# First 16 gathered sums of a token tile as diagonal products on TensorE, and the second tile's gelu and index transposes placed earlier

### What does this kernel compute?

```python
def block(args):                      # one tile of 128 tokens
    hx, ei, gi = args                 # hidden rows, 128 expert indices and gates per token
    u_sel = expert_u[ei]              # (128, 128, 2048)
    act = jax.nn.gelu(jnp.einsum("tkd,td->tk", u_sel, hx), approximate=False) * gi
    return jnp.einsum("tk,tkd->td", act, expert_v[ei])
...
x = x + gt2 * peer_ffn(h, ...)
return rms_norm(x, final_g)
```

### What does the change do?

Sixteen products with diagonal matrices replace the first 16 upper sums of tile 0: for j in 0 to 15, ScalarE makes `diag[j]` (identity times weight j of tile 0) between the one-hot groups of tile 0, and TensorE multiplies it with the gathered rows into `vsum[0][1]`. The products 0 and 1 come before the transposition of tile 1's weights, 2 and 3 behind it, and 4 to 15 behind every second one-hot group. `diag` lies in `H`, so the `v_lo` stream starts after product 15. VectorE's one-hots of tile 1 run in one piece. Gather j of the first eight `v_hi` gathers waits for the last `peer_u` dot of slot j, not for all dots. The very last dot goes from GpSimd and ScalarE to VectorE. VectorE makes seven dots of tile 1 ahead of the weights of tile 0. For tile 1 the index transposes, their copy, two half groups of one-hots and the gelu of 112 of 128 dots stand ahead of the last dots in ScalarE's order.

```diff
         def pooled(t, b):
-            return t == 1 or b >= PM0
+            return t == 1 and b < 15 or t == 0 and b >= PM0
-        USED_U = used_after(1, 15, 6)
+        USED_U = used_after(1, 15, 7)
+        NPV = 16
+        diag = [H[:, j * P:(j + 1) * P] for j in range(NPV)]
...
             sp.wait_ge(S["used"], NW + USED_U)
-            sp.wait_ge(S["pm_used"], pm_count(1, 15) + 1)
+            sp.wait_ge(S["pm_used"], pm_count(1, 14) + 1)
             for i1 in range(NK):
-                if i1 >= 4:
-                    sp.wait_ge(S["vs_used"], i1 - 3)
+                sp.wait_ge(S["vs_used"], NPV + max(0, i1 - 3))
                 sp.dma_start(vstream[i1 % 4], v_lo[i1, :, :]).then_inc(w_slot[i1 % 4], 16)
...
-                    elif ps == 2 and j == 0:
-                        multiply(1, 15)
-                    if ps == 2 and j < NW:
-                        pool.wait_ge(S["used"], NW + USED_U)
-                        pool.wait_ge(S["pm_sum"], pm_count(1, 15) + 1)
-                    elif ps >= 2:
-                        pool.wait_ge(S["used"], NW + USED_U + NSEL * (ps - 2) + j + 1 - NW)
+                    elif ps == 2 and j < NW:
+                        pool.wait_ge(S["sm_in"], NT)
+                        pool.wait_ge(S["pm_sum"], pm_count(1, 14) + 1)
+                        pool.wait_ge(S["used"], NW + used_after(1, 15, j))
+                    elif ps == 2 and j < NW + NPV:
+                        pool.wait_ge(S["vs_used"], j + 1 - NW)
+                    else:
+                        pool.wait_ge(S["used"], USED_U + NSEL * (ps - 2) + j + 1 - NPV)
...
+            def pv_sum(j0, j1):
+                for j in range(j0, j1):
+                    pe.wait_ge(g_slot[j % NW], 16 * (2 * 16 + j // NW + 1))
+                    for i in range(2):
+                        last = mm(vsum[0][1][:, i * 512:(i + 1) * 512], diag[j], vslot[j % NW][:, i * 512:(i + 1) * 512],
+                                  start=(j == 0), stop=(j == NPV - 1))
+                    last.then_inc(S["vs_used"], 1)
             for g in range(2 * 32):
                 t, k0 = g // 32, 4 * (g % 32)
                 if k0 == 0:
+                    pe.wait_ge(S["idx1_ready"], 8) if t else pe.wait_ge(S["dots_done"], 1)
+                    tr(PS[:, 2, 0:P], isel[:, t, 0, :], ident)
+                    tr(PS[:, 2, P:2 * P], isel[:, t, 1, :], ident).then_inc(S["selT_ps"], 1)
+                    if t == 1:
+                        pe.wait_ge(S["diag_ready"], NPV)
+                        pe.wait_ge(S["used"], NW + USED_U)
+                        pv_sum(0, 2)
                     pe.wait_ge(S["sel_ready"], t + 1)
-                    tr(PS[:, 2, 0:P], isel[:, t, 0, :], ident)
-                    tr(PS[:, 2, P:2 * P], isel[:, t, 1, :], ident)
-                    tr(PS[:, 2, 2 * P:3 * P], dots[:, t, :], ident).then_inc(S["selT_ps"], 1)
+                    tr(PS[:, 3, 0:P], dots[:, t, :], ident).then_inc(S["selT_ps"], 1)
+                    if t == 1:
+                        pv_sum(2, 4)
...
+                if t == 1 and g % 2 == 0 and 4 + (g - 32) // 2 < NPV:
+                    pv_sum(4 + (g - 32) // 2, 5 + (g - 32) // 2)
...
+            act.wait_ge(S["dots_done"], 1)
+            act.wait_ge(S["pm_sum"], pm_count(0, 15) + 1)
+            gelu(0, 0, NSEL)
+            index_out(0)
+            weight_out(0)
+            for g in range(32):
+                one_hot_both(g)
+                if g > 0:
                     wt_out(g - 1)
+                if 8 <= g < 8 + NPV:
+                    act_(diag[g - 8], ident, ACT.Copy, scale=dots[:, 0, g - 8:g - 7]).then_inc(S["diag_ready"], 1)
+                if g % 2 == 1 and g < 28:
                     product_sum(1, g // 2)
                     if g == 25:
                         gate_exp(1)
+            wt_out(31)
+            index_out(1)
+            one_hot_half(32)
+            one_hot_half(33)
+            act.wait_ge(S["used"], NW + used_after(1, 13, 6))
+            act.wait_ge(S["pm_sum"], pm_count(1, 13) + 1)
+            gelu(1, 0, 14 * NW)
+            product_sum(1, 14)
+            act.wait_ge(S["dots_done"], 2)
+            act.wait_ge(S["pm_sum"], pm_count(1, 14) + 1)
+            gelu(1, 14 * NW, NSEL)
+            weight_out(1)
+            for g in range(34, 64):
+                wt_out(g - 2)
+                one_hot_half(g)
+            wt_out(62)
             wt_out(63)
...
             dots_to(120, 128)
-            weights(0)
+            dots_end(0)
+            dots_to(128, 136)
+            weights(0, 0, NSEL, 1)
...
-            dots_to(248, 256)
-            weights(1)
-            dve.wait_ge(S["selT_sb"], 2)
-            one_hots(0, 11)
-            sums(0, 0, 1)
-            one_hots(11, 22)
-            sums(0, 1, 2)
-            one_hots(22, 32)
+            dots_to(248, 252)
+            weights(1, 0, 14 * NW, 2)
+            dots_to(252, 256)
+            dots_end(1)
+            own.post(v.memset(vsum[1][1], 0.0))
+            weights(1, 14 * NW, NSEL, 3)
+            dve.wait_ge(S["selT_sb"], 4)
+            one_hots(0, 32)
+            dve.wait_ge(S["vs_used"], NPV)
             sums(0, 2, 16)
```

More of the change, by code:

```diff
@@ L167, in build @@
             x2_done x2_sumsq x2_std h2_done h2T_ps h2T_sb q00_ps o0_ps q_done0 q_done1 qT_ps0 qT_ps1 qT_sb0 qT_sb1 sc_ps0 sc_ps1 sc_used sc1_sb sm_in sm_exp
-            idx0_ready idx1_ready h_ps pm_used pm_sum dots_done act_ready sel_ready selT_ps selT_sb oh_act oh_dve wt_ps wt_sb vs_used used x_out out_sumsq out_var out_std out_ready stored""".split()
+            idx0_ready idx1_ready h_ps pm_used pm_sum dots_done act_ready sel_ready diag_ready selT_ps selT_sb oh_act oh_dve wt_ps wt_sb vs_used used x_out out_sumsq out_var out_std out_ready stored""".split()
         S = {n: sem(n) for n in names}
@@ L1000, in wt_out, with index_out, weight_out, one_hot_both @@
                     .then_inc(S["wt_sb"], 1)
[L1001 to L1014, removed]
+            def index_out(t):
+                act.wait_ge(S["selT_ps"], 2 * t + 1)
+                act_(SELT[:, 0:2, :].rearrange("p w s -> p (w s)"), PS[:, 2, 0:2 * P], ACT.Copy).then_inc(S["selT_sb"], 1)
+                act.wait_ge(S["selT_sb"], 2 * t + 1)
+            def weight_out(t):
+                act.wait_ge(S["selT_ps"], 2 * t + 2)
+                act_(wT, PS[:, 3, 0:P], ACT.Copy).then_inc(S["selT_sb"], 1)
+                act.wait_ge(S["selT_sb"], 2 * t + 2)
+            def one_hot_both(g):
+                k0 = 4 * g
                 if g >= 2:
@@ L1017, in _ @@
                 rl = RL[:, g % 2, :, :, :]
-                own_k = range(4) if t == 0 else range(2)
-                for k in own_k:
+                for k in range(4):
                     steps.post(act_(rl[:, 0, k, :], col("iota"), ACT.Abs, scale=-1.0, bias=idx2T[:, k0 + k:k0 + k + 1]))
-                    if t == 0:
-                        steps.post(act_(rl[:, 1, k, :], col("iota"), ACT.Abs, scale=-1.0, bias=idx1T[:, k0 + k:k0 + k + 1]))
+                    steps.post(act_(rl[:, 1, k, :], col("iota"), ACT.Abs, scale=-1.0, bias=idx1T[:, k0 + k:k0 + k + 1]))
@@ L1023, in _ @@
                 steps.wait()
[L1024 to L1031, removed]
@@ L1032, in _, with one_hot_half @@
-                last.then_inc(S["oh_act"], 1)
-                if k0 > 0:
+                steps(act_(rl.rearrange("p w k n -> p (w k n)"), rl.rearrange("p w k n -> p (w k n)"), ACT.Relu,
+                           scale=-1.0, bias=1.0))
+                for k in range(4):
+                    last = act_(rl[:, 1, k, :], rl[:, 1, k, :], ACT.Copy, scale=wT[:, k0 + k:k0 + k + 1])
+                last.then_inc(S["oh_act"], 1)
+            def one_hot_half(g):
+                k0 = 4 * (g % 32)
+                act.wait_ge(S["wt_ps"], g - 1)
+                rl = RL[:, g % 2, :, :, :]
+                for k in range(2):
+                    steps.post(act_(rl[:, 0, k, :], col("iota"), ACT.Abs, scale=-1.0, bias=idx2T[:, k0 + k:k0 + k + 1]))
+                steps.wait()
+                half = rl[:, 0, 0:2, :].rearrange("p k n -> p (k n)")
+                act_(half, half, ACT.Relu, scale=-1.0, bias=1.0).then_inc(S["oh_act"], 1)
@@ L1034, in _, with gelu @@
+            def gelu(t, a, b):
+                act_(dots[:, t, a:b], dots[:, t, a:b], ACT.Gelu).then_inc(S["act_ready"], 1)
+            act.wait_ge(S["dots_done"], 1)
[6 more added lines that the diff above has]
+                if g > 0:
                     wt_out(g - 1)
-                if t == 0 and g % 2 == 1 and g < 28:
+                if 8 <= g < 8 + NPV:
+                    act_(diag[g - 8], ident, ACT.Copy, scale=dots[:, 0, g - 8:g - 7]).then_inc(S["diag_ready"], 1)
+                if g % 2 == 1 and g < 28:
@@ L1412, in dots_to @@
                     dve.wait_ge(g_slot[sl], 16 * (16 * t + blk + 1))
-                    v.scalar_tensor_tensor(uslot[sl], uslot[sl], 1.0, hrow[t] if pooled(t, blk) else h3[:, t, :], ALU.mult,
```

(24 more changed lines are left out.)

### What does the profiler show before the change?

One profiled execution on the slowest core, in us unless ns is written; L12 is line 12 of the kernel. 1 busy time (PEld: TensorE's weight loads), 2 busy tenths in 40 slices (PEclk: granted clock), 3 DMA queues, 4 the chain that ended last, 5 costly groups with the idle time before them and its releaser, 6 DMA issues.

```text
span 2101.9 us, 14887 instructions
## 1 busy us (share of the span) xinstructions
PE 1394.4 (66%) x4982; PEld 813.1 (39%) x4982; DVE 1507.7 (72%) x1830; ACT 429.5 (20%) x893; POOL 677.2 (32%) x606
## 2 busy tenths in 40 slices
PE   2899997989999998960000011122246999999991
PEld 2444544489887444430000011112234444444440
DVE  5745678776562227599999899999878665666667
ACT  2000111412121010010010255665754000000000
POOL 0001110000000004236465546566433444444442
PEclk8999997989998999985555555555569999999996
DMA  9999992033213828989899989999954999999996
GB/s 398 421 389 398 406 401 121 1 111 126 75 61 159 343 101 326 422 362 383 321 406 422 418 337 385 409 422 411 421 205 167 414 413 414 412 413 413 413 413 243
DMA packets 122020, 676.55 MB, mean 322 GB/s; under 512 B 13568, under 2 KB 13888, under 8 KB 65248
## 3 DMA queue, kind: packets, MB, share of 16 engines
q0 software_dynamic: 82944, 469.80, 55.9%
q1 hardware_dynamic: 38912, 205.84, 24.4%
q10 hardware_dynamic: 96, 0.03, 0.0%
HBM read 673.49 MB, written 2.13 MB: 321 GB/s over the span
## 4 chain that ended last, share of the span: by engine, by line
DMA 34%; DVE 33%; PE 21%; issue 8%; ACT 2%; POOL 2%; DVEq 0%; SPq 0%; POOLq 0%; ACTq 0%
DVE RING L1413 17%; DMA RING<-in_peer_u,RING 10%; DMA PT<-in_v_hi,RING 9%; DMA ACC<-in_v_hi,RING 8%; PE PS L644 5%; DVE PS L1419 4%; PE PS L384 4%; DMA RING<-in_ada_q 4%; DMA RING<-in_ada_w 2%; PE PS L634 2%; PE PS L627 2%; PE PS L605 1%; POOL PT L345 1%; DVE RING L1277 1%; PE PS L425 1%
## 5 line engine op out<-in xcount | busy, mean ns | idle before, releaser
L370 POOL DMA_INDIRECT RING<-in_peer_u,RING x256 | 289.6, 1131 | 512.5 <-DVE RING L1413 268.0
L788 PE MATMUL PS<-H,RING 128*128 128x512 f32 x1024 | 441.5, 594 | 3.7 <-DMA H<-in_v_lo 3.0
L1413 DVE SCALAR_TENSOR_TENSOR RING<-RING,PS 128x2048 f32<-128x2048 f32 x168 | 376.8, 2284 | 21.8 <-DMA RING<-in_peer_u,RING 20.3
L1419 DVE SCALAR_TENSOR_TENSOR PS<-PT,RING,PS 128x1024 f32<-128x1024 f32 x192 | 247.4, 1289 | 124.0 <-DMA PT<-in_v_hi,RING 116.5
L384 PE MATMUL PS<-RING 128*128 128x512 f32 (+1 forms) x704 | 299.3, 585 | 0.4 <-ACT MODT L847 0.4
L780 PE MATMUL PS<-ACC 128*128 128x128 f32 x512 | 107.8, 379 | 281.2 <-ACT ACC L1028 245.6
L788 PEld LDWEIGHTS PS<-H,RING 128*128 128x128 f32 x1024 | 195.0, 191 | 249.5 <-issue 244.8
L370 POOL DMA_INDIRECT PT<-in_v_hi,RING x192 | 180.3, 939 | 242.8 <-DVE PS L1419 232.7
L780 PEld LDWEIGHTS PS<-ACC 128*128 128x128 f32 x512 | 93.5, 275 | 295.8 <-ACT ACC L1028 255.1
L384 PEld LDWEIGHTS PS<-RING 128*128 128x128 f32 x704 | 135.1, 193 | 156.5 <-issue 152.3
L771 PE MATMUL PS<-MAT,PT 128*128 128x128 f32 x2 | 0.9, 474 | 281.0 <-DVE RING L1430 281.0
(11 more groups left out here) (278 smaller groups left out, 1817.8 us busy)
## 6 DMA issues: line engine op xcount, KB each, us to landing
RING<-in_weights_in SPq DMA_DIRECT2D x79, 1024.0 KB, 10.9
RING<-in_ada_w POOLq DMA_DIRECT2D x64, 1024.0 KB, 8.4
H<-in_v_lo SPq DMA_DIRECT2D x128, 512.0 KB, 6.7
RING<-in_ada_q SPq DMA_DIRECT2D x32, 1024.0 KB, 16.9
XW<-in_x SPq DMA_DIRECT2D x2, 2048.0 KB, 8.6
RING<-mod_rows SPq DMA_DIRECT2D x4, 1024.0 KB, 10.7
RING<-in_peer_u,RING POOLq DMA_INDIRECT x256, 11.8
PT<-in_v_hi,RING POOLq DMA_INDIRECT x192, 14.2
```

What stands on the lines that cost most here:

```text
L370: pool.indirect_dma_start(gslot[sl], None, table, bass.IndirectOffsetOnAxis(ap=eidx[:, t, j:j + 1], axis=0),).then_inc(g_slot[sl], 16)
L788: last = mm(PS[:, 2 * t + i, :], WT[t][:, i1, :], vstream[i1 % 4][:, i * 512:(i + 1) * 512], start=(i1 == 0), stop=(i1 == NK - 1))
L1413: v.scalar_tensor_tensor(uslot[sl], uslot[sl], 1.0, hrow[t] if pooled(t, blk) else h3[:, t, :], ALU.mult, ALU.mult, accum_out=dots[:, t, j ...
L1419: v.scalar_tensor_tensor(vsum[t][1], vslot[s], dots[:, t, ds(i * NW + s, 1)], vsum[t][1], ALU.mult, ALU.add).then_inc(S["used"], 1)
```

### How fast was the old version?

| what | value |
|---|---|
| time, median of 3 runs | 2107.23 us (2107.01 to 2109.26) |
| profiled execution: its own time | 2103.96 us |
| profiled execution: its span | 2101.9 us |
| last groups of one-hot products of tile 1 end, `v_lo` product starts | 1614 us |
| busy in 1900 to 1950 us: PE / DVE, share of DMA engines | 50.00 / 31.98 of 50 us, 1.03 at 413 GB/s |
| last wait of the gathered sums for a DMA in the chain of waits | from 2037.74 us for 14.26 us |
| end of the last output operation on DVE | 2096 us |
| eight one-hot matmuls (one group) at a granted clock of 0.5 | 2.08 us |
| the same at 1.0 | 1.13 us |
| one `v_hi` sum on DVE | 1.289 us |

### What did the forecast say?

The prediction took PE to bound the paired one-hot groups, DVE to limit stage U after its stall, and the v_lo stage to be fixed. 2107 - 10.5 (one-hot stage) - 5 (stage U) = about 2091.5 us, range 2084 to 2101.

### What happened to the run time?

Run time went down by 1.2%.

| what | before | changed |
|---|---|---|
| time, median of 4 runs each | 2108.24 us | 2084.37 us (2079.26 to 2087.2) |
| ratio | | 0.988, interval 0.9858 to 0.9902 |
| span of the profiled execution | 2101.9 us | 2082.0 us |

The change makes the kernel 1.2% faster. Applied to the 2107.23 us from which the forecast started, the ratio gives 0.988 x 2107.23 = about 2082 us, 25 us less; the forecast was 2091.5 us, 16 us less, with 2084 as the low end of its range.

The account below looks back on a forecast made before the run.

Parts of the forecast that it names:

- only the start of the last stage counts: v_lo product after the one-hot groups: its 441.5 us beside full DMA can't shrink, so only when it begins matters.
- The DMA engines are nearly idle in the one-hot stage: One-hot groups of tile 1, 1537 to 1614 us: DMA share put at 0.11.
- The groups start near 1539: Start of tile 1's one-hot groups: four products ahead cost what earlier gelu and last dot save; groups end near 1603.
- Twelve pairs of groups with one product each at about 4.1 us: One-hot stage: 2 x 1.13 + 1.72 us a pair, 49 us in all, eight groups left 14 us; 10 to 11 us saved.
- TensorE sets the pace of these pairs: One-hot stage of tile 1: twelve pairs of groups with one product each are bound by PE (TensorE), about 4.1 us each.
- VectorE (DVE) spends about 21 us on the sums: One-hot stage before the change: 16 sums of 1.29 us in two pieces, the first at 1555.58; otherwise a group takes 1.6 us.
- Stage U gives 5 us: peer_u gathers and dots: seven dots fill most of DVE's 9.47 us stall, part lost again to data not landed; 5 us saved.
- The sixteen diagonals are free on ScalarE: Diagonals of 0.39 us each go on ScalarE, which waits there for GpSimd's products anyhow.
- The way to the slower side: One-hot stage: PE's clock stays at 0.5, pairs take 92 us, stage ends some 35 us later, about 2127 us; slower 0.06.

### Why the forecast had the direction right and two of its terms too small

The kernel became 1.2% faster, 25 us, where 16 were forecast. The main cause is that VectorE no longer keeps TensorE waiting while tile 1's one-hot groups, of eight 128x128 matmuls each, are multiplied (the one-hot stage), because sixteen of its sums became products on TensorE. With the sixteen sums put back on VectorE and all else left, the kernel took 2095.0 us and its one-hot stage 76.6 us; with the products, 2075.1 us on the same chip and 58.5 us (by the ratios to the kernel before, 16 us apart). The second cause is that VectorE does seven dots of the other tile where it had stood still in stage U, the stage of the `peer_u` gathers and their dots: with these dots put back behind the weights of tile 0, and all else left, the kernel took 2093.5 us, by the ratios 11.6 us more.

- *That only the start of the last stage counts, as its bytes and matmuls stay the same.* Right: from the first `v_lo` matmul to the end it took 487.8 us before and 488.1 after, and between 487.5 and 488.9 in every other kernel.
- *The DMA engines are nearly idle in the one-hot stage.* This holds for the window that was read (a share of 0.11 in 1550 to 1560 us). Around VectorE's two blocks of sums, in 1560 to 1570 and 1590 to 1600 us, it was 0.95 and 0.96. The forecast's sum does not use it.
- *The groups start near 1539, as the four products ahead cost as much as the earlier gelu and last dot save.* Right in kind: from the last `peer_u` gather to VectorE's first one-hot it took 24.2 us before and 24.4 after, so the forecast's 2 us of loss did not come; with the sums on VectorE and no product ahead it took 20.8.
- *Twelve pairs of groups with one product each at about 4.1 us, the stage 10 to 11 us shorter.* This step failed by its size. A pair took 3.50 us. The forecast added up 1.13 us for each group, the busy time of eight matmuls that end in a wait, and 1.72 us for the product. When the product follows at once, two groups take 1.78 us of TensorE and not 2.26. With the 0.1 us by which the forecast rounded up, this is 12 x 0.6 = 7 us. The stage took 58.5 us where 64 were forecast, and began 2 us sooner against the kernel before than forecast: 18.4 us saved in place of 10.5. The Trainium skill, TensorE: Matmul & The Clock Gate, section "Step-by-step: what each phase is for", says the same in general: the drain of one matmul overlaps the next one's fill, so a stream costs less per matmul than a lone one. The trace agrees, 0.89 us for eight in a stream and 1.13 us for eight with an end to wait for.
- *That TensorE sets the pace of these pairs.* Right: with the products cut to eight columns a half, a pair took 3.20 us in place of 3.50, the pace of the groups without products (1.60 us each), and the stage 54.3 us in place of 58.5.
- *VectorE (DVE) spends about 21 us on the sums.* The pauses cost 23.3 us. For 21.7 of them TensorE stood idle beyond its usual gaps; the rest, about 1.5 us, is its first groups behind each pause, made at a granted clock of 0.50 (1.2 GHz) in 1568 to 1572 us, where it was 0.97 in 1556 to 1560, ahead of the pause. The Trainium skill, TensorE: Matmul & The Clock Gate, section "What's actually happening", has the clock gate at half rate by default and released by activity; this agrees with the trace.
- *Stage U gives 5 us, a part being lost to data not yet landed.* This step failed by its size too. With the seven dots moved and nothing else, stage U was 11.1 us shorter and the kernel 9 us faster; with them alone moved back, stage U was 11.0 to 11.9 us longer. The forecast took half of the 9.47 us of stall away for data; the waits for data were there but only 2.7 us. And it had no term for what the shift does beside GpSimd: small VectorE operations that begin during a 4.5 us multiplication of GpSimd last until its end, and after the shift one did so where two had (3.72 us, against 3.79 and 4.15). So VectorE gained 9.5 - 2.7 + 4.0 = 10.8 us. This is an account from the traces, the same in all seven profiles; no run separated the 4.0 us. VectorE was busy for 99% of the time from 1220 to 1400 us in both kernels, so it did not catch up there, and it freed slots late: from 1200 to 1300 us the transfers lacked 15.7 us at the full rate before and 4.5 after. Where it waits for data again, 11.9 us before and 11.8 after between 1400 and 1510 us, the gathers already run at 416 GB/s of the 422 that they reach, and what was not fetched earlier cannot be made up.
- *The sixteen diagonals are free on ScalarE.* Right as far as the traces show: stage U is as short with them (694.5 to 695.4 us) as in the kernel with the seven dots alone moved (695.0), which makes none.
- *The way to the slower side, TensorE at half clock through the stage.* It did not happen: the clock was 1.00 from 1536 us to the end of the stage. Only the first two products ran slower, 6.4 us against 3.4 for the next two. Its sum was also off: 92 us for the pairs in place of 49 is 43 us later and not 35, so about 2134 us and not 2127.

The terms of the forecast itself were added rightly, and both main ones were too small. Each part undone or done alone changed its own stretch, and the others behind the first gather by no more than 2 us, and the two stretches together, 10.7 and 18.4 us, are 29 us in the profiles; the medians show 24 to 30 us, as the part ahead of stage U differs from run to run by more than ten.

### What carries over to other kernels?

An engine that gives a part of its time to another stage's work costs more than that work, if the rest waits in a loop with it: look what the neighbours do in the pause, and whether one of them has a few tenths of a microsecond free in every round, where the same work fits. Price a matmul that joins a stream by the distance between starts in a stream, not by its busy time beside a wait. Count a stall in full where the engine has no idle time behind it and also where it later waits for the very transfers that its delay held up. And look in the trace which operations beside another engine's work are longer than their usual time, as moving the work moves these meetings too.

### What did the runs show of the hardware?

The part ahead of the first `peer_u` gather has the same instructions in all seven kernels, and took from 806.7 to 820.3 us. Its length goes with the granted clock of TensorE: the mean there, from the window of the whole part, was 0.93 in the shortest (the kernel before) and 0.91 in the longest (the changed kernel with the seven dots moved back):

```profile
0.00:806.70 806.70, 727.10 (x3112) 465.80 (x3113) 466.52 (x483) 134.15 (x218) 38.71 (x71) 0.93 0.59 232
```

```profile
0.00:820.30 820.30, 740.82 (x3112) 474.60 (x3113) 466.75 (x483) 134.23 (x218) 38.53 (x71) 0.91 0.58 229
```

TensorE's busy time differs by 13.7 us, that of VectorE by 0.2 and of ScalarE by 0.1. The other five lie between, though not in strict order: in the kernel whose later products had only eight columns a half, TensorE was busy for 737.5 us of 808.3, more than the 733.6 of 815.5 in the changed kernel. What sets the clock differently in equal programs was not tested. The part makes single times of this kernel uncertain by more than 10 us (the kernel before took from 2097.04 to 2114.44 us on one chip), so a part of the kernel is better compared by marks in the traces, which agreed within 2 us for equal stages.

In the dots of tile 1, a VectorE operation of 0.2 us (a conversion of 64 columns, an integer operation or a product on 32) took 3.71 to 4.16 us where it began during GpSimd's multiplication of 128x2048, and ended with it to 0.1 us, in all seven profiles. The dots and the top-k operations beside the same multiplication kept their length. Why some are held and others not was not tested.
